# Two heads' positional queries in one weight tile, with reordered work in two attention stages

## What was changed

The weight tile of the positional queries now holds the 64 plain columns of two heads (b and b + 1, b even), brought by two DMAs; the swapped copies are no longer multiplied. It is projected once per two heads, ScalarE copies the product from PSUM to SBUF, and VectorE rotates each head's 64 rows there in four steps (two of 32 rows, which do the swap, and two of 64 rows), spread over query tiles 1 to 4. The plain query's projection goes to query tile 3 or 4 in turn. In the last head, the splitting of the attention output for the begun output projection comes ahead of the copies of the turned probabilities and of the next maximum, and its last part ahead of the last transposes. In the even layer, a weight tile of the convolution is split before the last head's finish and not inside the convolution's second tile. In the window attention, the low part of the slope matmul is left out for every second pair (their slopes are powers of two, and the low part is zero), and VectorE's side work goes between maximum and normalisation.

```diff
...
             for h in range(2, count):
-                load_ahead(sp, k, j0, h, 2, 0, MLA_ROWS["r"] - 1 if h == count - 1 else 0)
+                if h < count - 1:
+                    load_ahead(sp, k, j0, h, 2, 0)
+                else:
+                    load_positional(sp, k, Tile(j0, h + 2, 2, 0), k.shift + j0 + h + 1 + MLA_ROWS["r"])
...
+def load_positional(sp, k, t, row):
+
+    sp.wait_ge(k.w_lo[t.slot], t.before)
+    for n, done in ((0, k.positional), (1, k.w_loaded[t.slot])):
+        sp.dma_start(k.w_raw[:, t.slot, 0:Q_KT * P].rearrange("p (t c) -> p t c", c=P)[:, :, HD * n:HD * n + HD],
+                     k.stream[row + 4 * n].rearrange("p (t c) -> p t c", c=P)[:, 0:Q_KT, 0:HD]).then_inc(done, 16)
+
...
@@ -1292,7 +1303,9 @@
 
     nc = k.nc
     j0, row0 = k.tile, k.shift + k.tile
-    k.tile += 4 * MLA_HEADS
+    tiles = [(name, b) for b in range(MLA_HEADS) for name in (MLA_ORDER if b % 2 == 0 else "vqk")]
+    k.tile += len(tiles)
+    k.shift += 4 * MLA_HEADS - len(tiles)
...
@@ -1303,7 +1316,7 @@
     qa = sb("qrope", [P, 2, S], F32R)
     vt, v, g = (sb(n, [P, S]) for n in ("vt", "v", "g"))
     y = g
-    t12 = sb("t12", [64, 2, S])
+    t12 = sb("t12", [P, 2, S])
...
+    def head_rows(b):
+        return slice(64 * (b % 2), 64 * (b % 2) + 64)
...
             t = Tile(j0, n, 2, 0)
-            row = 4 * (n // 4) + (MLA_ROWS[MLA_ORDER[n % 4]] if n < 4 * MLA_HEADS else n % 4)
+            if n < len(tiles) and tiles[n][0] == "r":
+                load_positional(sp, k, t, row0 + 4 * tiles[n][1] + MLA_ROWS["r"])
+                return
+            row = 4 * tiles[n][1] + MLA_ROWS[tiles[n][0]] if n < len(tiles) else 4 * MLA_HEADS + n - len(tiles)
             sp.wait_ge(k.w_lo[t.slot], t.before)
             sp.dma_start(k.w_raw[:, t.slot, :], k.stream[row0 + row]).then_inc(k.w_loaded[t.slot], 16)
...
                     if more:
                         units("v", b + 1)
                     turn_values(b)
-                if t == 2 and more:
+                if t == 2 and more and b % 2:
                     units("r", b + 1)
-                if t == 3 and more:
+                if t == 3 + b % 2 and more:
                     units("q", b + 1)
                 if not more and t:
                     begun.part(pe, t - 1)
+                    if t == 7:
+                        begun.part(pe, t)
                 if t == 6:
                     if more:
                         units("k", b + 1, whole)
@@ -1484,8 +1510,6 @@
                     rest()
                     if more:
                         scores(b + 1, 0)
-                    else:
-                        begun.part(pe, t)
         values(last, 3)
 
...
         def split(name, b):
+            if name == "r" and b < MLA_HEADS:
+                act.wait_ge(k.positional, 8 * b + 16)
...
                 act.activation(kh[par], proj("k", b), ACT.Copy).then_inc(s["kh"], 1)
+            elif name == "r":
+                if b:
+                    act.wait_ge(s["rb"], b)
+                act.activation(t12[:, 1, :], proj("r", b), ACT.Copy).then_inc(k.acc_free[t.slot], 1)
             else:
                 act.activation(qh[par], proj("q", b), ACT.Copy).then_inc(s["qh"], 1)
 
         def rotated(b):
             act.wait_ge(s["rb"], b + 1)
-            act.activation(qa[0:64, b % 2, :], t12[:, 0, :], ACT.Copy).then_inc(s["qah"], 1)
+            act.activation(qa[0:64, b % 2, :], t12[head_rows(b), 0, :], ACT.Copy).then_inc(s["qah"], 1)
...
         def values(b):
             for j in range(2):
...
         for b in range(MLA_HEADS):
             more = b < last
@@ -1539,6 +1569,12 @@
                     values(b)
                     if more:
                         evacuate("v", b + 1)
+                if not more:
+                    if t < 7:
+                        begun.high(act, t)
+                    if t == 6:
+                        act.wait_ge(s["y"], 4 * b + 2)
+                        begun.high(act, 7, bank(y, 0))
                 for n, at, w in pieces(t):
                     act.wait_ge(s["pt"], PIECES * b + n + 1)
                     act.activation(pth[t // 2 % 2][:, at:at + w, (t % 2) * P:(t % 2 + 1) * P],
@@ -1546,25 +1582,23 @@
                                    ACT.Copy).then_inc(s["pth"], 1)
                 if t == 0:
                     exp(b, 1)
-                if not more:
-                    if t < 7:
-                        begun.high(act, t)
-                    if t == 6:
-                        act.wait_ge(s["y"], 4 * b + 2)
-                        begun.high(act, 7, bank(y, 0))
                 if more:
-                    if t == 1:
+                    odd = b % 2
+                    if t == 1 and odd:
                         split("q", b + 1)
                     if t == 2:
+                        if odd:
+                            evacuate("r", b + 1)
                         split("k", b + 1)
-                    if t == 3:
+                    if t == 3 + odd:
                         evacuate("q", b + 1)
+                    if t == 5:
                         rotated(b + 1)
-                    if t == 4:
+                    if t == 4 + odd:
                         split("v", b + 2)
                     if t == 6:
                         evacuate("k", b + 1)
-                        split("r", b + 2)
+                        split("q" if odd else "r", b + 2)
                     if t == 7:
                         exp(b + 1, 0)
 
...
-        def rotate(b):
-            t = tile("r", b)
-            dve.wait_ge(k.tile_done[t.slot], t.before + 1)
-            acc = proj("r", b)
-            dve.tensor_tensor(t12[:, 1, :], acc[64:128, :], rope[64:128, :], ALU.mult).then_inc(s["ra"], 1)
-            dve.tensor_tensor(t12[:, 0, :], acc[0:64, :], rope[0:64, :], ALU.mult).then_inc(k.acc_free[t.slot], 1)
-            dve.wait_ge(s["ra"], b + 1)
-            dve.wait_ge(k.acc_free[t.slot], t.before + 1)
-            dve.tensor_tensor(t12[:, 0, :], t12[:, 0, :], t12[:, 1, :], ALU.add).then_inc(s["rb"], 1)
+        def rotate(b, part):
+            t, at = tile("r", b - b % 2), 64 * (b % 2)
+            turned, raw = t12[:, 0, :], t12[:, 1, :]
+            if part == 0 and not b % 2:
+                dve.wait_ge(k.acc_free[t.slot], t.before + 1)
+            if part < 2:
+                to, of = (at + 32 * m for m in (part, 1 - part))
+                dve.tensor_tensor(turned[to:to + 32, :], raw[of:of + 32, :], rope[64 + 32 * part:96 + 32 * part, :],
+                                  ALU.mult).then_inc(s["ra"], 1)
+            elif part == 2:
+                dve.wait_ge(s["ra"], 3 * b + 2)
+                dve.tensor_tensor(raw[at:at + 64, :], raw[at:at + 64, :], rope[0:64, :], ALU.mult).then_inc(s["ra"], 1)
+            else:
+                dve.wait_ge(s["ra"], 3 * b + 3)
+                dve.tensor_tensor(turned[at:at + 64, :], turned[at:at + 64, :], raw[at:at + 64, :], ALU.add
+                                  ).then_inc(s["rb"], 1)
 
         def rope_low(b):
             dve.wait_ge(s["qah"], b + 1)
-            dve.tensor_tensor(qa[64:128, b % 2, :], t12[:, 0, :], as_f32(qa[0:64, b % 2, :]), ALU.subtract
+            dve.tensor_tensor(qa[64:128, b % 2, :], t12[head_rows(b), 0, :], as_f32(qa[0:64, b % 2, :]), ALU.subtract
                               ).then_inc(s["qal"], 1)
 
...
@@ -1648,29 +1690,32 @@
                     output(b, t // 2 - 1)
                 if t < 7:
                     norm(b, t + 1)
+                odd = b % 2
                 if more:
-                    if t == 1:
+                    if t == 1 and odd:
                         split("q", b + 1)
                     if t == 2:
-                        rotate(b + 1)
                         split("k", b + 1)
                     if t == 6:
                         lower("k", b + 1)
-                if t + 2 < QT:
-                    maximum(b, t + 2)
                 if not more:
                     if t < 7:
                         begun.low(dve, t)
                     if t == 6:
                         begun.low(dve, 7, bank(y, 0))
+                if t + 2 < QT:
+                    maximum(b, t + 2)
                 if more:
-                    if t == 3:
+                    if t == 3 + odd:
                         lower("q", b + 1)
-                    if t == 4:
+                    for part in (((), (), (0, 1), (2,), (3,)) if odd else ((), (0,), (1,), (2,), (3,)))[t] if t < 5 else ():
+                        rotate(b + 1, part)
+                    if t == 6:
                         rope_low(b + 1)
+                    if t == 4 + odd:
                         split("v", b + 2)
                     if t == 6:
-                        split("r", b + 2)
+                        split("q" if odd else "r", b + 2)
                     if t == 7:
                         maximum(b + 1, 0)
         output(last, 3)
...
             root(b)
             if b < last:
```

(57 more changed lines are left out.)

## The program it belongs to

```python
def apply_rope(x, cos, sin):
    x1, x2 = jnp.split(x, 2, axis=-1)
    return jnp.concatenate([x1 * cos - x2 * sin, x2 * cos + x1 * sin], axis=-1)

# latent attention, 8 heads: 128 plain and 64 positional query columns each
q = jnp.einsum("bsc,chd->bshd", c_q, w_uq)
q_nope = q[..., :QK_NOPE]
q_rope = apply_rope(q[..., QK_NOPE:], cos[None, :, None], sin[None, :, None])
s = einsum(q_nope, k_nope) + einsum(q_rope, k_rope)      # causal softmax, then values

# even layer: differential attention, then a causal convolution of width 4 over 12 tiles of xbc
xbc = jax.nn.silu(causal_dwconv(xbc, conv_w, conv_b))

# sliding window, 16 heads, slope of head h: 2 ** (-8 * (h + 1) / 16)
logits = logits - sl * dist.astype(jnp.float32)
```

## The kernel as it stood

| what | value |
|---|---|
| median of 3 runs | 2683.78 us (2682.32 to 2684.13) |
| profiled execution, its own time | 2680.93 us |
| span of that execution | 2679.1 us |
| TensorE matmul busy | 2492.9 us (93%) |
| VectorE busy | 1554.9 us (58%) |
| ScalarE busy | 1205.8 us (45%) |
| latent heads 676 to 716 us: TensorE, VectorE, ScalarE busy | 38.97, 22.78, 17.64 us of 40 |
| window attention 2250 to 2569 us: TensorE, VectorE, ScalarE busy | 311.01, 210.72, 159.50 us of 319 |

### One profiled run, no edit

The page is one execution under the profiler, slowest core; times in us unless marked ns, Lnnn a source line. Parts: engine busy times, 40 slices in busy tenths (PEclk is TensorE's granted clock), DMA queues, the critical chain, the costliest instruction groups (busy, mean ns, idle before and its releaser), DMA issues. The chain is left out here.

```text
span 2679.1 us, 32582 instructions
## 1 busy us (share of the span) xinstructions
PE 2492.9 (93%) x12221; PEld 2061.5 (77%) x12221; DVE 1554.9 (58%) x2817; ACT 1205.8 (45%) x2176; POOL 191.7 (7%) x114
## 2 busy tenths in 40 slices
PE   5999698998999989899999998999899998999988
PEld 3777477876888767688888887888787776888876
DVE  6655456344565546666666666552666664666664
ACT  4555433223444444455555555331445433554542
POOL 0000021100000025000000000000121220000012
PEclk9999899999999999999999999999899998999998
DMA  3112331122212232111011110233444421111133
GB/s 108 64 65 77 118 114 59 53 89 86 82 60 95 76 110 86 33 40 40 29 35 40 40 39 34 90 121 143 140 144 142 136 69 36 40 31 47 38 124 110
DMA packets 89688, 206.56 MB, mean 77 GB/s; under 512 B 7120, under 2 KB 39760, under 8 KB 88528
## 3 DMA queue, kind: packets, MB, share of 16 engines
q1 hardware_dynamic: 89552, 204.72, 23.3%
HBM read 163.73 MB, written 40.96 MB: 76 GB/s over the span
## 5 line engine op out<-in xcount | busy, mean ns | idle before, releaser
L197 PE MATMUL acc<-operand_hi,w_hi 128*128 128x512 f32 x1862 | 757.2, 407 | 58.2 <-DVE w_lo L192 17.8
L199 PE MATMUL acc<-operand_hi,w_lo 128*128 128x512 f32 x1862 | 735.5, 395 | 0.0
L198 PE MATMUL acc<-operand_lo,w_hi 128*128 128x512 f32 x1862 | 734.0, 394 | 0.0
L197 PEld LDWEIGHTS acc<-operand_hi,w_hi 128*128 128x128 f32 x1862 | 355.5, 191 | 140.7 <-issue 32.2
L199 PEld LDWEIGHTS acc<-operand_hi,w_lo 128*128 128x128 f32 x1862 | 354.1, 190 | 77.6
L198 PEld LDWEIGHTS acc<-operand_lo,w_hi 128*128 128x128 f32 x1862 | 355.7, 191 | 69.2 <-issue 2.6
L186 ACT ACTIVATE w_hi<-w_raw 128x1024 fp32r<-128x1024 f32 (+1 forms) x209 | 202.4, 969 | 348.4 <-PE aux L199 164.6
L192 DVE TENSOR_TENSOR w_lo<-w_raw,w_hi 128x1024 fp32r<-128x1024 f32 (+1 forms) x209 | 234.1, 1120 | 213.7 <-ACT w_hi L186 213.1
L197 PE MATMUL aux<-operand_hi,w_hi 128*128 128x512 f32 x618 | 254.0, 411 | 45.3 <-DVE out_a_w2l L763 28.3
L198 PE MATMUL aux<-operand_lo,w_hi 128*128 128x512 f32 x618 | 245.1, 397 | 0.0
L199 PE MATMUL aux<-operand_hi,w_lo 128*128 128x512 f32 x618 | 244.9, 396 | 0.0
(11 more groups left out here) (410 smaller groups left out, 4163.7 us busy)
## 6 DMA issues: line engine op xcount, KB each, us to landing
w_raw<-in_stream SPq DMA_DIRECT2D x209, 512.0 KB, 3.7
ssd_e<-cs_scratch SPq DMA_DIRECT2D x8, 1024.0 KB, 6.9
g_scratch<-ssd_work SPq DMA_DIRECT2D x12, 512.0 KB, 2.9
ssd_xbc<-g_scratch SPq DMA_DIRECT2D x8, 768.0 KB, 5.2
y_scratch<-rnn_y SPq DMA_DIRECT2D x10, 512.0 KB, 3.1
out_a_raw<-y_scratch SPq DMA_DIRECT2D x20, 256.0 KB, 5.6
resid<-in_x SPq DMA_DIRECT2D x8, 512.0 KB, 7.9
g_scratch<-mlai_g SPq DMA_DIRECT2D x8, 512.0 KB, 2.9
```

The source lines that it names most:

```text
L197: pe.matmul(out, w_hi, x_hi, start=first, stop=False)
L198: pe.matmul(out, w_hi, x_lo, start=False, stop=False)
L199: return pe.matmul(out, w_lo, x_hi, start=False, stop=last)
```

## Timing with the edit

Change in run time: -0.32%.

The changed kernel took 2673.87 us (median of 7 runs, 2668.79 to 2677.16); the kernel before, on the same chip, 2682.32 us (7 runs). The ratio is 0.9968, with a 95% interval from 0.9954 to 0.9981: faster by about 8.5 us, where 32 us had been forecast. The profiled execution took 2668.79 us and spans 2667.0 us, 12.1 us less than the one of before.

What follows compares the result with a forecast made beforehand. TensorE was taken to bound the kernel where the change acts. The terms 16.5 + 7.7 + 6 + 4 - 2 = 32 us took 2683.8 to 2652 us, range 2643 to 2664 us.

Steps and rivals of the forecast that it cites:

- The removed positional projections: Latent heads: four of eight positional projections removed, 72 matmuls of 512 columns at about 0.23 us, saving about 16.5 us.
- The added work: Latent heads: one more VectorE rotation step per head, one ScalarE copy per two heads; 2 us of new short waits.
- The rival: Latent and window steps, 64 each: TensorE waits 0.4 us for probabilities, 51 us, about 2701 us; slower by over 0.2%: 0.02.
- The slope matmuls of every second pair: Window attention: low slope matmul of four pairs removed, 64 matmuls of 256 columns at 0.12 us, saving 7.7 us.
- The convolution's early split: Convolution: weight tile's low part ready early, so about 6 us of TensorE's single 6.4 us standstill go.
- The last head: Last latent head: low operand made before the next maximum; of 6.1 us in five waits, 4 us go.

## Looking back

### Why the prediction was right in its direction and wrong in its size

The measured gain is 8.5 us (2682.32 to 2673.87 us, ratio 0.9968), where 32 us had been forecast. The main cause: VectorE's side work for the next head was put ahead of the output multiplication that TensorE's transposes wait for. TensorE's waits on that multiplication rose from 2.1 us to 21.0 us, and ate all that the 72 removed matmuls had been worth. With the rotated query's low part put one query tile earlier the kernel took 2657.34 us, with the rotation one query tile earlier as well 2650.00 us, and the waits were 10.7 and 1.0 us. With the latent layer left as it was and only the rest of the change kept, the kernel took 2670.51 us (ratio 0.9957): the latent part as written brought no gain that can be measured.

- **The removed positional projections would save 16.5 us.** The price was right: where the waits are gone, the seven head periods (from one head's value transposes to the next head's) take 265.0 us and not 283.3 us. In the changed kernel they took 288.0 us, 4.7 us more than before. The sum of it: 16.4 us of matmuls out (72 at 0.228 us), 18.9 us of waits in, 4.6 us in for the lower clock, and 2.4 us out that is not split up; part of that is short waits of the kernel before that are gone. Of the lower clock, 1.7 us are in head 3 (16 value matmuls in 5.20 us and not 3.51) and 2.9 us in head 6.
- **The added work would cost 2 us, as neither VectorE nor ScalarE is near its limit.** This is the step that failed. VectorE is busy for 57% of a head (22.78 of 40 us), but what matters is what stands in its program order ahead of the instruction that TensorE waits for. At query tile 7 the 1.22 us low part stood there as an added piece, and TensorE waited 1.47 to 1.49 us in heads 0 to 5 and 2.49 us in head 6, where it had waited 0.17 us. At query tile 5, in heads 0, 2 and 4, two rotation steps of 1.22 us stood in VectorE's unbroken run of work where the kernel before had one low part, so that the multiplication came 7.20 us after the maximum and not 5.84; TensorE waited 1.50 us there, 0.95 us in odd heads and 2.29 us in head 6. The prediction looked at where the rotated query is needed (the next head's first scores), and not at what waits behind it.
- **The rival: with fewer fillers (the projections put between scores and transposes), and with VectorE's side work ahead of the normalisation, TensorE would wait 0.4 us for the probabilities at each step, 51 us in all, and the kernel would take 2701 us.** It did not happen in this form. The waits for copied probabilities ahead of the value matmuls went from 1.6 to 0.9 us in the latent heads (636 to 962 us), and in the window attention those for normalised probabilities went from 5.2 to 6.7 us. The rival was near in one thing, that VectorE's order makes TensorE wait, but it named another instruction and, for the latent heads, the fillers too. The kernel before, with all eight projections and only the low part moved late, took 2695.17 us (10.5 us more) and had 11.0 us of waits on the output multiplication; and without the projections these waits went when the order was mended.
- **The slope matmuls of every second pair would save 7.7 us.** About right: the window attention went from 318.7 to 309.8 us, 8.9 us less. VectorE's new order there was changed together with them, and the granted clock of 2250 to 2300 us was 0.97 before and 1.00 after, so how the surplus of 1.2 us divides is not shown.
- **The convolution's early split would save 6 us.** Too much: the wait fell from 6.4 to 4.0 us, and the stretch from the last differential value transposes to the step-size transposes from 207.1 to 205.1 us. Only one tile was split ahead; the next tile's split still stands behind the first tile's convolution work in VectorE's order (1685.12 us), and TensorE meets the wait one tile later.
- **The last head would win 4 us.** A little more: the waits for the low operand went from five of 6.1 us in all to one of 1.3 us, while a wait of 2.5 us for copied probabilities came in (967.62 us), and the last head with the start of the projection went from 48.6 to 43.2 us.
- **Left out of the sum:** the start of head 0 came 2.4 us later (649.2 to 651.6 us). Its first scores wait 4.1 us, and not 2.5, for the low part of the plain query, which stands behind a longer rotation, and the granted clock of 640 to 660 us was 0.83 where it had been 0.91.

The forecast of 2652 us is close to what the kernel does with the two pieces placed otherwise (2650.00 us, ratio 0.9872). That is partly luck, as the convolution gave 2 us and not 6; and a forecast has to price the order as it is written.

### What to carry to other kernels

When work is taken from the bottleneck engine and given to one that is half idle, don't compare busy shares: go through the receiver's program order and find, for each new piece, the next instruction behind it that the bottleneck waits for. A piece of 1.2 us added ahead of such an instruction went with waits of 1.0 to 2.5 us, fourteen in the seven heads, though the engine was idle about 40% of the time; with the pieces one query tile earlier these waits came to 1.0 us in all. Shared banks are where to look first: the wait here was for a bank that the output and the transposes share.

### What the runs showed of the hardware

- Low clock came with short repeated waits. The kernel before had a mean granted clock of 1.00 from 660 to 960 us. The changed kernel had three windows of 10 us at 0.83 (from 805, 915 and 930 us), and the kernel before with the low part late had two windows of 20 us at 0.91 and a shorter fall at 940 us. None of the waits ahead of these falls was longer than 2.5 us; ahead of the first they were 0.95 and 1.49 us. The two kernels whose wait at query tile 7 was mended had 1.00 from 800 to 940 us, though one of them still waited up to 1.5 us at query tile 5 of heads 0 to 5 and 2.29 us in head 6. So what it takes for a fall is not shown. By the Trainium skill (TensorE: Matmul & The Clock Gate, What's actually happening) activity is what holds the clock up; here a head with a fall took 1.7 us more than its like (43.9 and 42.2 us).
- The VectorE operations of the rotation cost the same on 32 rows (partitions) as on 64. The two steps on 32 rows took 1.22 us each, and those on 64 rows 1.22 us too, as did the low part of the key on 128 rows (678.22 us), all with 1,024 columns. So splitting the swap into two halves added a whole operation per head:

```profile
L1650 DVE TENSOR_TENSOR mlah_t<-mlah_t,mla_rope x16: 1212/1218/1223, 632.9 to 905.4; 32x1024 f32<-32x1024 f32 x16
L1654 DVE TENSOR_TENSOR mlah_t<-mlah_t,mla_rope x8: 1205/1218/1220, 635.4 to 913.1; 64x1024 f32<-64x1024 f32 x8
```

  (Durations are lowest, median and highest in ns.) The Trainium skill (VectorE: DVE Perf Modes, Why `tensor_reduce` can't reduce along partition axis) says that the data streams along the free dimension, with a lane of its own for each partition; the trace agrees.
